# Memory attention's normalization on GpSimd, its weights loaded in an earlier stage, and cached keys scored in another order

## The chip, the cores and the metric

The kernel runs on one core of a Trainium2 chip, as one program. The metric is the time of one execution in microseconds (us) on the device. Engines are named TensorE (PE in the rows), VectorE (DVE), ScalarE (ACT), GpSimd (POOL) and SyncE (SP, which only starts transfers here). Matmuls write into eight banks of PSUM, 128 rows by 512 fp32 each.

## What is computed

One step of a hybrid decoder layer, in fp32: 4096 prompt tokens and 8 new tokens pass through one normalization and one wide projection, which feeds three groups of heads; their outputs are gated, projected back and added to the input. The change touches three places of it.

```python
def in_projection(x, g_norm, w_in, b_f):
    z = rmsnorm(x, g_norm) @ w_in         # cut into q, k, v, f, gate_a, u, gate_s, q_m, gate_m
    log_f = log_sigmoid(f + b_f)
...
def fox_attend(q, c_q, q_pos, k, v, c_k):  # prompt: 6 heads, causal; new tokens: against cached pages
    s = q @ k * HEAD_DIM ** -0.5 + c_q - c_k   # c: running sum of log_f
    return softmax(s, causal) @ v
...
def memory_attend(q, k, v):                # 4 heads of 64, 256 memory tokens
    s = q @ k * HEAD_DIM ** -0.5
    return softmax(s) @ v
```

## The kernel before, in words

The program is a chain of stages, each a block in which every engine has its own list of instructions in the order in which the code issues them; semaphores join the lists, and nothing reorders them. A stage opens when all engines have ended the one before.

**Input projection** (`project_prompt`). 8 blocks of 512 tokens. In each, the weight columns come in 8 segments (`SEGS`: q, k, v, ga, u, gs, qm, gm); SyncE loads a segment into one of two slots (`load_w`), VectorE splits it into a rounded and a rest part (`split`, L612 and L614, 1.5 or 1 MB), TensorE multiplies (L783, 24 matmuls for each of 24 outputs), ScalarE moves the result out and starts its store. In the last block (`last`) there is more: the 8 new tokens are projected after one output of each segment (L799) and their four partial sums added by VectorE (`new_tokens_sum`); the log forget gates are made (`gates_split`, `gates_scan`), summed along the tokens by two matmuls (L805, L807), negated (`gates_sums`), turned by TensorE (L812, L813) and stored (`gates_rows`); and 16 sets of cached keys (2 for each new token, four pages each) are multiplied with the queries and summed by VectorE (`past.scores`, L1855 and L1857). SyncE loads a set in `load_keys`, one transfer for the queries (L1844) and four pages (L1848), into one of two buffers, so a load waits for the set two before it. The tuple `KEYS_IN` says how many sets SyncE has issued after each `load_w`; weights and keys stand in one queue.

**Prompt attention** (`fox_prompt`). 6 heads, from 1091 to 2421 us. GpSimd sets a few constants at its start and is idle afterwards.

**Memory attention** (`memory_prompt`). First keys and values of the 256 memory tokens: SyncE loads the gains, the tokens and 2 MB of weights (L1610 to L1612), VectorE waits for all three (`loaded`), normalizes, and TensorE turns and multiplies (L1741, L1746, L1751). Then 8 blocks of 512 queries, in pairs, 4 tiles of 128 queries each, 32 tiles in all. A tile: TensorE makes the scores of 4 heads into two banks (`scores`, L1762); VectorE takes the maxima (`prepare`, L1667, one for each bank); ScalarE makes the exponentials with their sums (L1726, 4 heads); VectorE inverts the sums (L1675) and normalizes (`normalize`, L1679, 4 heads); TensorE transposes (L1778, 2 for each head); VectorE copies the result out of PSUM (`take`, L1687, two copies). After 4 tiles TensorE multiplies with the values (L1789, 8 matmuls that the profile shows as 16) and VectorE multiplies with the gate (L1703). Scores have two pairs of banks and exponentials two buffers, each used by every second tile. The order on TensorE and VectorE is written out:

```python
# TensorE, tile t                          # VectorE, tile t
if t + 1 < NT: scores(i, j, t + 1)         normalize(i, j, t)
...transposes of tile t...                 if t + 1 < NT: prepare(i, j, t + 1)
                                           take(i, j, t)
```

At the end of a block TensorE makes the first scores of the next block and then the value matmuls; VectorE takes the first maxima of the next block and then gates. GpSimd's only instruction in the stage is the reciprocal root for two columns (L1636).

Of the kernel before, what the change touches and what calls it, by code (L numbers as in the profile page):

```python
# [415 lines left out]
def project_prompt(nc, c, x_prompt, w_in, g_norm, k_out, v_out, ssm_c, a, o, past):  # L416
# [40 lines left out]
    with ExitStack() as s:  # L457
# [35 lines left out]
        KEYS_IN = (0, 2, 2, 6, 10, 14, 16)  # L493
# [111 lines left out]
        def _(dve):  # L605
# [65 lines left out]
            def gates_rows():  # L671

                dve.wait_ge(f_pe, 3)
                dve.tensor_copy(c_rows[:, 0, :], c.bank[0][:, 0:P]).then_inc(f_dve, 1)
                dve.tensor_copy(c_rows[0:NF * FT - P, 1, :], c.bank[0][0:NF * FT - P, P:2 * P]).then_inc(f_dve, 1)
                dve.tensor_copy(c.lfs[:], lf[0:8, FT, :])

# [31 lines left out]
            def body(tb, j, last):  # L709
                if not last:  # L710
                    squares(tb + 1)
                if last:
                    new_tokens_turned()
                    new_tokens_sum(0)
                split(tb, 2)
                if not last:
                    normalize(tb + 1)
                for si in range(3, NSEG):
                    if last:
                        new_tokens_sum(si - 2)  # L720
                        if si >= 4:
                            past.scores(dve, 4 * si - 14, keys)
                            past.scores(dve, 4 * si - 13, keys)
                    if last and si == NSEG - 1:
                        gates_scan()
                    split(tb, si)
                    if last and si < NSEG - 1:
                        past.scores(dve, 4 * si - 12, keys)
                        past.scores(dve, 4 * si - 11, keys)
                    if last and si == NSEG - 2:  # L730
                        gates_split()
                    if not last and si - 1 in TURN_SEGS:
                        for k in range(2):
                            low(tb + 1, 1 - j, 2 * TURN_SEGS.index(si - 1) + k)
                if last:
                    new_tokens_sum(NSEG - 2)
                    gates_sums()
# [12 lines left out]
        def _(pe):  # L750
# [15 lines left out]
            def body(tb, j, last):  # L766
                pe.wait_ge(lo_done, KD * (tb + 1))
                for n, (si, m) in enumerate(outs):
# [40 lines left out]
                    if last and si == NSEG - 1 and m == 0:  # L809
                        pe.wait_ge(f_dve, F_NEG)  # L810
                        negc = c.negc[:].rearrange("p h t -> p (h t)")
                        pe.transpose(c.bank[0][:, 0:P], negc[:, 0:P], c.ident[:]).then_inc(f_pe, 1)  # L812
                        pe.transpose(c.bank[0][0:NF * FT - P, P:2 * P], negc[:, P:NF * FT], c.ident[:]).then_inc(f_pe, 1)  # L813
# [4 lines left out]
        def _(act):  # L818
# [15 lines left out]
            def body(tb, j, last):  # L834
                fm = tm = 0
                for n, (si, m) in enumerate(outs):
# [45 lines left out]
                    if last and n + 1 == seg_end[NSEG - 3]:  # L882
# [14 lines left out]
def fox_prompt(nc, c, k_out, v_out):  # L897
# [87 lines left out]
    with ExitStack() as s:  # L985
# [148 lines left out]
        def _(pool):  # L1134
# [430 lines left out]
def memory_prompt(nc, c, mem, g_mem, w_kv, mk_out, mv_out):  # L1565
# [5 lines left out]
    with ExitStack() as s:  # L1571
# [6 lines left out]
        x = sb("mem_x", [P, MT, D])  # L1578
        w = sb("mem_w", [P, KD, 2 * WM])
        gm = sb("mem_g", [P, KD])  # L1580
# [12 lines left out]
        loaded, step, powed, pe1 = sem("mem_loaded"), sem("mem_step"), sem("mem_powed"), sem("mem_pe")  # L1593
# [14 lines left out]
        def _(sp):  # L1608
            with nc.allow_non_contiguous_dma(reason="1024 gains"):
                sp.dma_start(gm[:], g_mem.rearrange("o (k p) -> p (o k)", p=P)).then_inc(loaded, 16)  # L1610
            sp.dma_start(x[:], mem.rearrange("o (t p) d -> p (o t) d", p=P)).then_inc(loaded, 16)
            sp.dma_start(w[:], w_kv.rearrange("o (k p) n -> p (o k) n", p=P)).then_inc(loaded, 16)  # L1612

# [19 lines left out]
        @block.gpsimd  # L1633
        def _(pool):
            pool.wait_ge(step, MT + 1)
            pool.tensor_tensor(rstd[:], rin[:], c.minus_half[:, 0:MT], ALU.pow).then_inc(powed, 1)  # L1636

        @block.vector
        def _(dve):
            dve.sem_inc(og_done, 2 * NHP)  # L1640
            dve.sem_inc(pt_done, 4 * NT)
            dve.sem_inc(norm_done, 2 * NT * NM)
            dve.wait_ge(loaded, 48)
# [27 lines left out]
            def normalize(i, j, t):  # L1671

                n = 4 * j + t
                dve.wait_ge(exp_done, at(2 * NT * NM, i, NM * (n + 1)))
                dve.reciprocal(rtot[:, t % 2, :], tot[:, t % 2, :]).then_inc(r_done, 1)  # L1675
                dve.wait_ge(r_done, 8 * i + n + 1)
                dve.wait_ge(tr_done, at(32, i, 4 * (n - 1)))
                for h in range(NM):
                    dve.tensor_scalar(pn[:, t % 2, h, :], p[:, t % 2, h, :], rtot[:, t % 2, h:h + 1], None,  # L1679
                                      ALU.mult).then_inc(norm_done, 1)  # L1680
# [9 lines left out]
            def body(i, last):  # L1690
                for j in range(2):
                    for t in range(NT):
                        normalize(i, j, t)
                        if t + 1 < NT:
                            prepare(i, j, t + 1)
                        take(i, j, t)
                    if not (last and j == 1):
                        prepare(i + j, 1 - j, 0)
                    dve.wait_ge(q_in[j], 32 * (i + 1))
                    dve.wait_ge(o_stored[j], at(16, i, 0))  # L1700
                    for m in range(NHP):
                        dve.wait_ge(o_done, 2 * NHP * i + NHP * j + m + 1)
                        dve.tensor_tensor(og[:, j, m, :], c.bank[6 + m][:], gate[:, j, m, :], ALU.mult  # L1703
                                          ).then_inc(og_done, 1)

            prepare(0, 0, 0)
            with dve.Fori(0, NB // 2 - 1) as i:
                body(i, False)
            body(NB // 2 - 1, True)
# [24 lines left out]
        def _(pe):  # L1734
# [32 lines left out]
            def body(i, last):  # L1767
                for j in range(2):
                    for t in range(NT):
                        if t + 1 < NT:  # L1770
                            scores(i, j, t + 1)
                        n = 4 * j + t
# [8 lines left out]
                    if not (last and j == 1):  # L1781
                        scores(i + j, 1 - j, 0)
# [836 lines left out]
def build(nc, a, o):  # L2619
# [16 lines left out]
    with ExitStack() as s:  # L2636
# [18 lines left out]
        with nc.cleanup_on_exit():  # L2655
            fox_prompt(nc, c, o["k_prompt"], o["v_prompt"])
        memory_prompt(nc, c, a["mem_prompt"], a["g_mem"], a["w_mem_kv"], o["memk_prompt"], o["memv_prompt"])
# [36 lines left out]
```

## Time and profile before

| | |
|---|---|
| median of 3 runs | 3414.58 us (3405.83 to 3418.07) |
| the profiled execution | 3408.44 us, its span 3406.4 us |
| busy: TensorE, VectorE, ScalarE, GpSimd | 92%, 59%, 29%, 20% |
| mean granted TensorE clock | 0.951 of full |

The rows of the profile are of one execution, and times in them count from the start of its span. A row of a timeline gives start, duration, engine, line, operation, output and inputs, how many instructions it merges, and in brackets the idle time before it with what ended it. Busy time of TensorE counts an instruction until the end that is modelled for it. The clock is given as a share of full speed: 1.00 is 2.4 GHz, 0.50 is 1.2 GHz. Spans on GpSimd are rough.

### The profile page before, as it was taken

The numbers are of one execution on the slowest core, as the hardware profiler recorded it, in microseconds if no ns is written. First come the engines' busy times: TensorE is split into PE (matmuls) and PEld (weight loads), VectorE is DVE, ScalarE is ACT, GpSimd is POOL, SyncE is SP. The second block draws the span as 40 slices with busy tenths as digits, with TensorE's granted clock in tenths as the row PEclk, the third lists the DMA queues.
The fourth block names the chain that finished last, engine by engine and source line by source line (L and its number), as shares of the span: only waits on it lengthen the run. The fifth ranks groups of instructions, "written<-read, shape, count | busy, mean of one in ns | idle before, by whom it ended". The sixth has DMA issues, their size and how long they took to land. (4 is left out here: it accounts for less than half of the span.)

```text
span 3406.4 us, 43038 instructions
## 1 busy us (share of the span) xinstructions
PE 3137.2 (92%) x14908; PEld 2121.3 (62%) x14908; DVE 2003.0 (59%) x3301; ACT 988.5 (29%) x1969; POOL 695.6 (20%) x1307
## 2 busy tenths in 40 slices
PE   7999999999996999999999999999676896599998
PEld 6888888888775545454554454544343553388886
DVE  6434434434366887877778778786377564534443
ACT  1111111111112445444454444544233111122221
POOL 3474875875780000000000000000000000000000
PEclk9999999999997999999999999999877787699999
DMA  6545545545476202001020010100211786344541
GB/s 197 174 144 193 181 151 190 188 145 190 135 233 173 50 15 47 21 24 40 19 47 22 21 43 19 31 18 4 71 62 56 202 224 200 95 131 125 151 136 60
DMA packets 363217, 359.88 MB, mean 106 GB/s; under 512 B 178052, under 2 KB 305772, under 8 KB 363012
## 3 DMA queue, kind: packets, MB, share of 16 engines
q1 hardware_dynamic: 296226, 264.36, 27.0%
q10 hardware_dynamic: 61872, 74.09, 6.4%
q0 software_dynamic: 4928, 18.96, 1.4%
q8 instruction: 111, 1.82, 0.2%
q14 instruction: 80, 0.66, 0.1%
HBM read 257.61 MB, written 99.61 MB: 105 GB/s over the span
## 5 line engine op out<-in xcount | busy, mean ns | idle before, releaser
L1332 ACT ACTIVATE p<-bank,ncol 128x512 f32<-128x512 f32 (+1 forms) x864 | 532.7, 653 | 691.7 <-PE bank L1495 467.7
L1186 DVE TENSOR_REDUCE pm<-bank 128x1 f32<-128x512 f32 (+2 forms) x864 | 525.4, 640 | 198.3 <-PE bank L1425 155.4
L783 PE MATMUL bank<-xhi,whi 128*128 128x512 f32 x1024 | 412.2, 403 | 15.9 <-DVE wlo L614 14.8
L783 PE MATMUL bank<-xhi,wlo 128*128 128x512 f32 x1024 | 405.8, 396 | 0.0
L783 PE MATMUL bank<-xlo,whi 128*128 128x512 f32 x1024 | 404.8, 395 | 0.0
L1445 PE MATMUL bank<-p,v_tok 128*64 128x512 f32 (+2 forms) x1728 | 402.6, 572 | 0.9 <-ACT o_parts L1313 0.5
L1494 PE MATMUL bank<-qhi,kst 128*128 128x512 f32 (+1 forms) x864 | 375.3, 434 | 6.7 <-ACT p L1332 5.4
L1425 PE MATMUL bank<-kone,qone 66*128 66x512 f32 (+2 forms) x864 | 338.7, 409 | 19.5 <-DVE pm L1186 15.3
L1495 PE MATMUL bank<-qlo,kone 65*128 65x512 f32 (+1 forms) x864 | 328.5, 380 | 0.0
L1494 PEld LDWEIGHTS bank<-qhi,kst 128*128 128x128 f32 x864 | 163.3, 189 | 209.8 <-issue 128.2
L612 DVE CAST whi<-wraw 128x3072 fp32r<-128x3072 f32 (+2 forms) x64 | 106.6, 1665 | 293.9 <-PE bank L783 275.5
L1221 DVE TENSOR_TENSOR p_pairs<-p 128x512 f32<-128x512 f32 (+2 forms) x432 | 256.2, 623 | 33.7 <-ACT p L1332 33.0
L1636 POOL TENSOR_TENSOR mem_rstd<-mem_rin,minus_half 128x2 f32<-128x2 f32 x1 | 0.7, 726 | 1342.9 <-DVE mem_rin L1648 1342.9
L783 PEld LDWEIGHTS bank<-xhi,whi 128*128 128x128 f32 x1024 | 193.8, 189 | 63.1 <-DVE wlo L614 16.5
L783 PEld LDWEIGHTS bank<-xhi,wlo 128*128 128x128 f32 x1024 | 193.6, 189 | 45.5
L783 PEld LDWEIGHTS bank<-xlo,whi 128*128 128x128 f32 x1024 | 194.3, 190 | 42.7
L1445 PEld LDWEIGHTS bank<-p,v_tok 128*64 128x64 f32 x1728 | 116.8, 136 | 167.0 <-issue 118.8
L1425 PEld LDWEIGHTS bank<-kone,qone 66*128 66x128 f32 x864 | 165.9, 195 | 81.9 <-DVE pm L1186 50.3
L614 DVE TENSOR_TENSOR wlo<-wraw,whi 128x3072 fp32r<-128x3072 f32 (+2 forms) x64 | 203.3, 3177 | 2.2
L2592 PE MATMUL bank<-wo_hi,mx_hi 128*128 128x512 f32 x512 | 203.1, 397 | 0.8 <-DVE wo_raw L2510 0.8
L292 POOL TENSOR_TENSOR st_part<-st_part,sp_turns 128x64 f32<-128x64 f32 (+3 forms) x360 | 196.7, 546 | 28.2
L2592 PE MATMUL bank<-wo_lo,mx_hi 128*128 128x512 f32 x512 | 200.3, 391 | 0.0
(396 smaller groups left out, 4840.2 us busy)
## 6 DMA issues: line engine op xcount, KB each, us to landing
wraw<-in_w_in SPq DMA_DIRECT2D x40, 1536.0 KB, 7.2
x_tok<-in_x_prompt SPq DMA_DIRECT2D x32, 512.0 KB, 5.5
wraw<-in_w_in SPq DMA_DIRECT2D x16, 1024.0 KB, 5.8
gate_t<-fstage ACTq DMA_DIRECT2D x64, 256.0 KB, 2.8
mx_x<-in_x_prompt SPq DMA_DIRECT2D x32, 512.0 KB, 3.7
out_y_prompt<-mx_xo ACTq DMA_DIRECT2D x32, 512.0 KB, 4.1
wraw<-in_w_in SPq DMA_DIRECT2D x8, 1560.0 KB, 8.3
ssm_consts<-st_part POOLq DMA_DIRECT2D x12, 1024.0 KB, 5.4
```

The source lines that it names most:

```text
L292: self.done(self.pool.tensor_tensor(out, x, y, op))
L612: dve.tensor_copy(hi, raw).then_inc(whi_done, 1)
L614: dve.tensor_tensor(wlo[:, slot, :, 0:w], raw, hi.bitcast(F32), ALU.subtract).then_inc(wlo_done, 1)
L783: mm = pe.matmul(dst, lhsT, rhs, start=(k == 0 and ws is whi and xs is xhi), stop=(k == KD - 1 and ws is wlo))
L1186: dve.tensor_reduce(pm[:, b % 2, r, ch:ch + 1], c.bank[XB + n % NPRE][:, 0:w], AX.X, ALU.max).then_inc(pre_max, 1)
L1221: dve.tensor_tensor(out[:, q1:512], p[:, n % PS, q1:512], p[:, (n + 1) % PS, q1:512], ALU.add).then_inc(paired, 1)
L1332: act.activation(p[:, n % PS, q0:512], c.bank[score_bank[n]][:, q0:512], ACT.Exp, bias=ncol[:, KG * r + i:KG * r + i + 1]).then_inc(ex, 1)
L1425: mm = pe.matmul(bank[:, 0:w], qone[:, b % QS, q], kone[:, 512 * ch:512 * ch + w], start=True, stop=True)
L1445: pe.matmul(c.bank[OB][rows, q0:512], v[:, KG * r + i, :], p[:, (n0 + i) % PS, q0:512], start=(r == 0 and q0 == 0), stop=(r == b and i >= ...
L1494: pe.matmul(bank[:, q0:512], kst[:, j * P:(j + 1) * P], qhi[:, b % QS, q0:512], start=True, stop=False)
L1495: mm = pe.matmul(bank[:, q0:512], kone[0:HD + 1, j * P:(j + 1) * P], qlo[0:HD + 1, b % QS, q0:512], start=False, stop=True)
L2592: mm = pe.matmul(c.bank[4 + 2 * (t % 2) + h][:], ms_[:, j, k, t * P:(t + 1) * P], ws_[:, k, 512 * h:512 * (h + 1)], start=(k == 0 and ws_ ...
```

## The change

In memory attention the four normalizing passes of a tile move from VectorE to GpSimd, each waiting for the tile's reciprocal and for the transposes of the tile two before. VectorE takes the maxima of the next tile ahead of the reciprocal of this one. The first scores and maxima of the next block are put ahead of the last tile's transposes and reciprocal, and the gating of a block moves into the first tile of the next block, between reciprocal and copies. The three loads of the stage are issued by GpSimd in prompt attention, into memory that both stages share. In the last projection block the key sets are loaded and scored at other places (`KEYS_IN`, `key_scores`), the gates are split after segment gs, scanned after segment qm's split and summed after the last split, the cumulative matmuls move from behind qm to behind gs, and bank 1 takes the turned rows in place of bank 0, for which the last two projections of new tokens get a wait each.

```diff
-        KEYS_IN = (0, 2, 2, 6, 10, 14, 16)
+        KEYS_IN = (0, 2, 6, 10, 12, 14, 16)
...
+            def key_scores(i):
+                past.scores(dve, 2 * i, keys)
+                past.scores(dve, 2 * i + 1, keys)
...
                 split(tb, 2)
+                if last:
+                    key_scores(0)
...
                 for si in range(3, NSEG):
                     if last:
                         new_tokens_sum(si - 2)
-                        if si >= 4:
-                            past.scores(dve, 4 * si - 14, keys)
-                            past.scores(dve, 4 * si - 13, keys)
+                        if si < 5:
+                            key_scores(2 * si - 5)
+                    split(tb, si)
                     if last and si == NSEG - 1:
+                        gates_sums()
+                    if last:
+                        key_scores(2 if si == 3 else si)
+                    if last and si == NSEG - 3:
+                        gates_split()
+                    if last and si == NSEG - 2:
                         gates_scan()
-                    split(tb, si)
-                    if last and si < NSEG - 1:
-                        past.scores(dve, 4 * si - 12, keys)
-                        past.scores(dve, 4 * si - 11, keys)
-                    if last and si == NSEG - 2:
-                        gates_split()
...
+                        if si >= NSEG - 2:
+                            pe.wait_ge(f_dve, F_NEG if si == NSEG - 2 else F_ROWS)
...
-                    if last and si == NSEG - 2 and m == 1:
+                    if last and n + 1 == seg_end[NSEG - 3]:
                         pe.wait_ge(f_dve, F_SCAN)
-                        pe.wait_ge(sx_evac, SXQ * (NSEG - 1))
+                        pe.wait_ge(sx_evac, SXQ * (NSEG - 3))
...
+            load_memory(nc, c, pool, a["mem_prompt"], a["g_mem"], a["w_mem_kv"])
...
+def load_memory(nc, c, engine, mem, g_mem, w_kv):
+    with nc.allow_non_contiguous_dma(reason="1024 gains"):
+        engine.dma_start(c.mem_g[:], g_mem.rearrange("o (k p) -> p (o k)", p=P)).then_inc(c.mem_loaded, 16)
+    engine.dma_start(c.mem_x[:], mem.rearrange("o (t p) d -> p (o t) d", p=P)).then_inc(c.mem_loaded, 16)
+    engine.dma_start(c.mem_w[:], w_kv.rearrange("o (k p) n -> p (o k) n", p=P)).then_inc(c.mem_loaded, 16)
...
+            for i in range(NB // 2):
+                for j in range(2):
+                    for t in range(NT):
+                        n = 4 * j + t
+                        pool.wait_ge(r_done, 8 * i + n + 1)
+                        pool.wait_ge(tr_done, at(32, i, 4 * (n - 1)))
+                        for h in range(NM):
+                            pool.tensor_scalar(pn[:, t % 2, h, :], p[:, t % 2, h, :], rtot[:, t % 2, h:h + 1], None,
+                                               ALU.mult).then_inc(norm_done, 1)
...
-            dve.wait_ge(loaded, 48)
+            dve.wait_ge(c.mem_loaded, 48)
...
-                        normalize(i, j, t)
                         if t + 1 < NT:
                             prepare(i, j, t + 1)
+                        elif not (last and j == 1):
+                            prepare(i + j, 1 - j, 0)
+                        invert(i, j, t)
+                        if t == 0 and not (is_first and j == 0):
+                            gated(i + j - 1, 1 - j)
                         take(i, j, t)
...
                         if t + 1 < NT:
                             scores(i, j, t + 1)
+                        elif not (last and j == 1):
+                            scores(i + j, 1 - j, 0)
...
-                    if not (last and j == 1):
-                        scores(i + j, 1 - j, 0)
```

How the change moves instructions, at three places. First VectorE in memory attention, tiles inside a block, before (mem_nmax are the maxima, mem_rtot the reciprocal, mem_pn the normalized exponentials, mem_pt the copies):

```order
L1675 RECIPROCAL mem_rtot<-mem_tot 128x4
L1676 ISA
L1677 REGISTER_ALU
L1679 TENSOR_SCALAR mem_pn<-mem_p,mem_rtot 128x256 x4
L1666 ISA
L1667 TENSOR_REDUCE mem_nmax<-bank 128x2
L1666 REGISTER_ALU
L1667 TENSOR_REDUCE mem_nmax<-bank 128x2
L1686 REGISTER_ALU
L1687 COPY mem_pt<-bank 128x4x128 x2
```

And now, for the first two tiles of the stage:

```order
L1687 TENSOR_REDUCE mem_nmax<-bank 128x2 x4
L1696 RECIPROCAL mem_rtot<-mem_tot 128x4
L1703 COPY mem_pt<-bank 128x4x128 x2
L1687 TENSOR_REDUCE mem_nmax<-bank 128x2 x2
L1696 RECIPROCAL mem_rtot<-mem_tot 128x4
L1703 COPY mem_pt<-bank 128x4x128 x2
```

The passes are gone from this list, and the maxima of the next tile stand ahead of the reciprocal in place of behind it.

Second, TensorE in memory attention, a tile inside a block of the change (mem_kt and mem_q: scores; ident and mem_pn: transposes):

```order
L1783 MATMUL bank<-mem_kt,mem_q 128x256 x4
L1797 REGISTER_ALU
L1799 REGISTER_ALU
L1801 MATMUL bank<-ident,mem_pn 128x128 x2
L1797 REGISTER_ALU
L1801 MATMUL bank<-ident,mem_pn 128x128 x2
L1797 REGISTER_ALU
L1799 REGISTER_ALU
L1801 MATMUL bank<-ident,mem_pn 128x128 x2
L1797 REGISTER_ALU
L1801 MATMUL bank<-ident,mem_pn 128x128 x2
L1783 MATMUL bank<-mem_kt,mem_q 128x256 x4
```

Inside a block this is the order of before, line for line: scores of the next tile, then the transposes of this one. Only at a block's end have scores moved.

Third, VectorE in the last projection block of the change, from the split of segment v to the split of ga (whi and wlo: the two parts of the weights; x_tok and past_qk: a set of cached keys; zq and zst: sums of the new tokens):

```order
L612 CAST whi<-wraw 128x3120
L614 TENSOR_TENSOR wlo<-wraw,whi 128x3120
L1876 TENSOR_TENSOR x_tok<-x_tok 128x1536
L1878 TENSOR_REDUCE past_qk<-x_tok 128x24
L1876 TENSOR_TENSOR x_tok<-x_tok 128x1536
L1878 TENSOR_REDUCE past_qk<-x_tok 128x24
L630 TENSOR_TENSOR zq<-zq 8x2x384
L634 TENSOR_TENSOR zst<-zq 8x384
L1876 TENSOR_TENSOR x_tok<-x_tok 128x1536
L1878 TENSOR_REDUCE past_qk<-x_tok 128x24
L1876 TENSOR_TENSOR x_tok<-x_tok 128x1536
L1878 TENSOR_REDUCE past_qk<-x_tok 128x24
```

Before, the first set of keys stood behind the split of ga, and four sets between any two later splits; now four stand ahead of ga and four ahead of u, and two behind each later split.

## Rows read from the trace of the kernel before

**Rows 1.** The page, busy time of each engine.

```profile
PE 3137.2 (92%) x14908; PEld 2121.3 (62%) x14908; DVE 2003.0 (59%) x3301; ACT 988.5 (29%) x1969; POOL 695.6 (20%) x1307
```

**Rows 2.** Busy time by windows: window, its length, each engine, granted clock, transfers.

```profile
930.00:1088.00 158.00, 134.85 (x674) 106.09 (x672) 102.13 (x77) 32.26 (x65) 75.98 (x114) 0.91 0.69 209
...
2464.00:2640.00 176.00, 127.29 (x630) 73.50 (x626) 130.97 (x304) 65.26 (x256) 0.00 (x0) 0.76 0.17 57
2516.00:2524.00 8.00, 5.06 (x24) 3.62 (x22) 6.58 (x18) 3.04 (x13) 0.00 (x0) 0.50 0.00 0
```

**Rows 3.** Timeline of one tile of memory attention, VectorE.

```profile
2533.70 0.18 DVE L1675 RECIPROCAL mem_rtot<-mem_tot 128x4 f32<-128x4 f32 x1 [0.35 <-ACT mem_p L1726]
2533.91 1.14 DVE L1679 TENSOR_SCALAR mem_pn<-mem_p,mem_rtot 128x256 f32<-128x256 f32 x4
...
2537.79 0.18 DVE L1675 RECIPROCAL mem_rtot<-mem_tot 128x4 f32<-128x4 f32 x1 [0.35 <-ACT mem_p L1726]
```

**Rows 4.** Timeline, first and last reciprocal of the stage's 32.

```profile
2466.48 0.18 DVE L1675 RECIPROCAL mem_rtot<-mem_tot 128x4 f32<-128x4 f32 x1 [1.54 <-ACT mem_p L1726]
...
2628.87 0.18 DVE L1675 RECIPROCAL mem_rtot<-mem_tot 128x4 f32<-128x4 f32 x1 [0.35 <-ACT mem_p L1726]
```

**Rows 5.** GpSimd's operations with a scalar, lines 295 and 396: minimum, median, maximum ns.

```profile
L295 POOL TENSOR_SCALAR v_fi<-v_t,sgn x2: 342/347/352, 64.2 to 64.6; 128x24 f32<-128x24 f32 x2
...
L295 POOL TENSOR_SCALAR nai<-ai,sgn x1: 827/827/827, 90.6 to 90.6; 128x216 f32<-128x216 f32 x1
L295 POOL TENSOR_SCALAR uc<-uc x1: 373/373/373, 92.1 to 92.1; 128x216 f32<-128x216 f32 x1
...
L396 POOL TENSOR_SCALAR st_part<-c_ri,sgn x6: 449/451/452, 225.0 to 896.4; 128x64 f32<-128x64 f32 x6
```

**Rows 6.** Timeline of memory attention, its start and one block turn.

```profile
2462.48 2.00 PE L1762 MATMUL bank<-mem_kt,mem_q 64*128 64x256 f32 x16 [0.78 <-DVE mem_kt L1660]
2463.65 1.29 DVE L1667 TENSOR_REDUCE mem_nmax<-bank 128x2 f32<-128x512 f32 x2 [1.22 <-PE bank L1762]
...
2542.10 1.14 DVE L1679 TENSOR_SCALAR mem_pn<-mem_p,mem_rtot 128x256 f32<-128x256 f32 x4
...
2542.58 1.97 PE L1778 MATMUL bank<-ident,mem_pn 128*128 128x128 f32 x8 [2.13 <-DVE mem_pn L1679]
...
2544.48 2.08 PE L1762 MATMUL bank<-mem_kt,mem_q 64*128 64x256 f32 x8
2544.58 0.69 DVE L1687 COPY mem_pt<-bank 128x512 f32<-128x512 f32 x1 [0.16 <-PE bank L1778]
...
2546.48 4.74 PE L1789 MATMUL bank<-mem_pt,mem_kv 128*64 128x512 f32 x16
2546.58 1.29 DVE L1667 TENSOR_REDUCE mem_nmax<-bank 128x2 f32<-128x512 f32 x2 [1.31 <-PE bank L1762]
```

**Rows 7.** Timeline, the opening of memory attention.

```profile
2425.14 0.38 SPq L1610 DMA_DIRECT2D mem_g<-in_g_mem  x1
...
2436.94 1.23 DVE L1645 CUSTOM_DVE_ANT_0 mem_junk<-mem_x 128x1024 bf16<-128x1024 f32 x1 [15.93 <-DMA mem_w<-in_w_mem_kv]
```

**Rows 8.** The last projection block: TensorE's waits, key sets, and landing of pages.

```profile
1011.29 4.04 SPq L1848 DMA_DIRECT2D x_tok<-in_cache_k  x4
...
1022.40 0.80 PE L783 MATMUL bank<-xhi,whi 128*128 128x512 f32 x1 [8.68 <-DVE wlo L614]
...
1047.14 0.80 PE L783 MATMUL bank<-xhi,whi 128*128 128x512 f32 x1 [4.33 <-DVE wlo L614]
...
1048.79 1.75 DVE L1857 TENSOR_REDUCE past_qk<-x_tok 128x24 f32<-128x1536 f32 x1
...
1069.06 1.01 PE L805 MATMUL bank<-small,upper 128*128 128x192 f32 x2 [7.90 <-DVE small L664]
...
1072.52 0.79 PE L783 MATMUL bank<-xhi,whi 128*128 128x512 f32 x1 [1.82 <-DVE wlo L614]
...
x_tok<-in_cache_k SPq DMA_DIRECT2D x64, 192.0 KB, 3.1
```

More of the change, by code:

```diff
@@ L808, in body @@
                                   skip_group_check=True).then_inc(f_pe, 1)
-                    if last and si == NSEG - 1 and m == 0:
+                    if last and si == NSEG - 2 and m == 1:
                         pe.wait_ge(f_dve, F_NEG)
+                        pe.wait_ge(sx_evac, SXQ * (NSEG - 2))
                         negc = c.negc[:].rearrange("p h t -> p (h t)")
-                        pe.transpose(c.bank[0][:, 0:P], negc[:, 0:P], c.ident[:]).then_inc(f_pe, 1)
-                        pe.transpose(c.bank[0][0:NF * FT - P, P:2 * P], negc[:, P:NF * FT], c.ident[:]).then_inc(f_pe, 1)
+                        pe.transpose(c.bank[1][:, 0:P], negc[:, 0:P], c.ident[:]).then_inc(f_pe, 1)
+                        pe.transpose(c.bank[1][0:NF * FT - P, P:2 * P], negc[:, P:NF * FT], c.ident[:]).then_inc(f_pe, 1)
             blocks(pe, body)
@@ L881, in body @@
                                           ).then_inc(z_stored[si % 2], 16)
-                    if last and n + 1 == seg_end[NSEG - 3]:
+                    if last and n + 1 == seg_end[NSEG - 4]:
                         act.wait_ge(f_dve, 3)
@@ L1608, in _ @@
         def _(sp):
[L1609 to L1612, printed above, removed]
             def load(i, j):
@@ L1669, in prepare, with invert @@
                                       negate=True).then_inc(max_done, 1)
-            def normalize(i, j, t):
+            def invert(i, j, t):
                 n = 4 * j + t
                 dve.wait_ge(exp_done, at(2 * NT * NM, i, NM * (n + 1)))
+                dve.wait_ge(norm_done, at(2 * NT * NM, i, NM * (n - 1)))
                 dve.reciprocal(rtot[:, t % 2, :], tot[:, t % 2, :]).then_inc(r_done, 1)
[L1676 to L1680, printed above, removed]
             def take(i, j, t):
@@ L1688, in take, with gated, body @@
                                     c.bank[4 + b][:].rearrange("p (h k q) -> p h k q", h=2, k=MT)).then_inc(pt_done, 1)
-            def body(i, last):
+            def gated(i, j):
+                dve.wait_ge(q_in[j], 32 * (i + 1))
+                dve.wait_ge(o_stored[j], at(16, i, 0))
+                for m in range(NHP):
+                    dve.wait_ge(o_done, 2 * NHP * i + NHP * j + m + 1)
+                    dve.tensor_tensor(og[:, j, m, :], c.bank[6 + m][:], gate[:, j, m, :], ALU.mult).then_inc(og_done, 1)
+            def body(i, is_first, last):
                 for j in range(2):
                     for t in range(NT):
-                        normalize(i, j, t)
                         if t + 1 < NT:
                             prepare(i, j, t + 1)
-                        take(i, j, t)
-                    if not (last and j == 1):
[L1698 to L1704, printed above, removed]
-            prepare(0, 0, 0)
-            with dve.Fori(0, NB // 2 - 1) as i:
-                body(i, False)
-            body(NB // 2 - 1, True)
+                        elif not (last and j == 1):
[3 more added lines that the diff above has]
+                            gated(i + j - 1, 1 - j)
+                        take(i, j, t)
+            prepare(0, 0, 0)
+            body(0, True, False)
+            with dve.Fori(1, NB // 2 - 1) as i:
+                body(i, False, False)
+            body(NB // 2 - 1, False, True)
+            gated(NB // 2 - 1, 1)
         @block.scalar
@@ L1780, in body @@
                             tr.then_inc(tr_done, 1)
-                    if not (last and j == 1):
-                        scores(i + j, 1 - j, 0)
                     pe.wait_ge(pt_done, at(4 * NT, i, 2 * (4 * j + NT)))
```

27 lines of the change are left out of this document (14 added, 13 removed).

## The prediction

> **What bounds the kernel now.** I read the page first, then the busy time by windows, then the timeline inside two of those windows. Over the whole run TensorE is the bound: 92% busy [rows 1]. The change touches two stretches where it is not. In the last block of the input projection (930 to 1088 us) TensorE is busy 134.85 of 158 us, at a granted clock of 0.91 of full. In memory attention (2464 to 2640 us) TensorE has 127 us of work in 176, VectorE 131, ScalarE 65 and GpSimd none [rows 2]: no engine is full, so a round of waits sets the pace. A third place is the gap ahead of memory attention.
>
> One tile of that round [rows 3]: the reciprocal starts at 2533.70, the four normalizing passes follow on VectorE (1.14 us), then the two maxima, which release ScalarE's four exponentials; for the last of these VectorE waits 0.35, and the next reciprocal starts at 2537.79. So a tile takes 4.09 us, and the scores of the next tile lie in their banks long before. The first and last reciprocals, 2466.48 and 2628.87 [rows 4], enclose 31 intervals: 24 inside a block at 4.09 (98.2 us) and 7 block turns with the other 64.2 us, 9.2 each.
>
> **Memory attention: the new round.** The 128 normalizing passes leave VectorE (32 x 1.14 = 36 us of its time) for GpSimd. What matters is who then waits for whom. VectorE's order becomes maxima(t+1), reciprocal(t), copies(t), and TensorE's inside a block stays scores(t+1), transposes(t). So reciprocal(t+1) stands behind maxima(t+2); these need scores(t+2), which TensorE does only behind transposes(t), and the last of these needs the last GpSimd pass of tile t. Exponentials drop out of the round, but scores and both maxima come into it, and every pass is in it at GpSimd's price.
>
> The price of a pass is the open cost: no row shows 128x256 with a scalar per partition on GpSimd. Four rows stand near [rows 5]. With a scalar per partition it took 347 ns for 24 columns, 451 ns for 64 (six of six within 449 to 452) and 827 ns for 216: a straight line, 2.5 ns a column above 0.29 us. The same operation with constants instead took 373 ns for 216. The line gives 0.29 + 256 x 2.5 ns = 0.93 us a pass; the constant form scaled up gives 0.41; the floor I allow is VectorE's own pace, 1.14 us for four [rows 3]. I take 0.93, since those rows are the very form that the change issues: x = 3.7 us for four passes. The Trainium skill, GPSIMD Engine Reference, section Engine selection, says that a one-input operation on GpSimd runs at roughly line rate; with that page's 1.2 GHz this would be 0.21 us a pass, an estimate, and the whole change would come out near the faster rival below. The 827 ns row of this trace speaks against it for this form, the 373 ns row nearly for it.
>
> The rest of a plain tile [rows 6]: reciprocal to first pass 0.25; last pass to TensorE 0.1; the last head's two transposes 0.5 at the low clock (8 in 1.97), half that at the high; from the start of scores to the first maximum 2.10 at the low clock (2544.48 to 2546.58) or 1.17 at the high (2462.48 to 2463.65); two maxima 1.2 (1.29, the next instruction entering a little before their end). That is 4.15 + x low, 3.0 + x high. Which clock: between 2516 and 2524, with TensorE busy 5 of 8 us, the grant stayed at 0.50, the 1.2 GHz level [rows 2]; over the whole stage it is 0.76. The new round leaves TensorE idler still, so I take one tile in three high: 3.77 + x.
>
> A block turn: 0.25 + x, then 2.0 until the last copy is done (passes end 2543.24, second copy ends 2545.27), 4.74 for the 16 value matmuls, and, because scores(1) of the next block stand behind them and reciprocal(0) behind maxima(1), another 1.17 + 1.2: 9.36 + x [rows 6]. Scores(0), now put ahead of the last transposes, are early but release nothing here. The gating of the old block now stands between reciprocal(0) and copies(0) of the new one, under its passes; without that cover its two products, each as wide as a copy (0.69 [rows 6]), would cost 1.4 a turn.
>
> Sum: 24 x 3.77 + 7 x 9.36 + 31x = 156.0 + 31x, against 162.4; the last tile adds x - 1.1. So the stage changes by 32x - 7.5 us: **+111** at x = 3.7. Ends: +92 with the clock high throughout (32x - 26), +127 with it low (32x + 8).
>
> **The early loads.** Now the loads are issued at 2425.14, and VectorE begins at 2436.94, after 15.9 us without work that end with the weights [rows 7]. In the change GpSimd's queue issues them right after its few constants at the start of prompt attention, 1.3 ms ahead. VectorE can begin when the stage opens: **-11.8**. Queries then have the queues to themselves and are needed 20 us later. The 3.2 MB fall among prompt attention's first loads of keys and queries instead; bounds 0 and 11.8 (all of it ahead of them), taken +1, as those loads are issued first. The semaphore clean-up between the stages moves behind memory attention: 0. It exists once on either side.
>
> **The last projection block.** TensorE waits there for VectorE's weight splits and gate sums: 8.68 us at 1022.4, 4.33 at 1047.1, 7.90 at 1069.1, 1.82 at 1072.5 [rows 8], 22.7 in all, because up to four cached key sets are scored between two splits. A set costs VectorE about 3.5 us, and on the sync queue about 5 us of issue (4.04 for its four pages, the queries' row ahead of them) and 3.1 to land; its load waits for the set two before it [rows 8]. The weight loads stand in that queue behind key loads, so I walked both lists forward. New: sets 0 and 1 scored at 950 to 958, 2 and 3 by 970, the "ga" split by 975 (TensorE wants it at 976), sets 4 to 7 by 995, the "u" split by 1001 (wanted at 995: **a new wait of 5 to 8 us**), the "gs" split by 1015 (wanted 1021), "qm" by 1028 (1040), "gm" by 1042 (1053); the cumulative sums are ready 2 us before TensorE asks. Added waits before the last two sample projections are met by 3 and 5 us. So 22.7 becomes 5 to 8, with one slow restart in place of three: **-18**, ends -24 (no wait left) and -8 (each key load 1 us slower, as the queue is asked for the same bytes in less time).
>
> **Total** against the profiled execution (3408.44, its span 3406.4): +111 - 11.8 + 1 - 18 = +82, that is 3490.5. That run lies 6.1 below the median of 3414.58; put on the median, **3497**. Its own range, from the ends: 3471 to 3534.
>
> **Rivals.**
> *GpSimd keeps pace (faster).* If four passes took VectorE's 1.14 us, TensorE would be busy over half of each round and could hold the high clock: 32 x 1.14 - 26 = +10.5, total -18, **3396**. For it: the 373 ns row, and VectorE freed of 36 us. Against: the three rows with a scalar per partition. The sign turns at x = 1.7 at the high clock, 1.1 at the low-high mix; VectorE's freed time alone gives nothing, since it was not full.
> *The constant form's price.* 0.41 a pass, x = 1.64: +45 mixed or +26 high, total +17 to -2, **about 3422**, no change that can be told.
> *Half-way.* 0.65 a pass, x = 2.6 (code that overlaps neighbouring passes, or a slope that flattens): +76, total +47, **3462**.
> *The respacing turns against itself.* The "u" split slips further, 20 us in place of 5 to 8, a new wait about as long as the old sum: this part gives 0, total +100, 3515; the sign is the forecast's.
> *The change does not do what it says.* "Next tile's scores first" is already true inside a block; the order of the instructions shows it moves only at the turns. This is in the forecast.
>
> **How the numbers follow.** Forecast 0.72 with the respacing rival 0.04, half-way 0.07, constant form 0.10, faster 0.07. A measurement of this kernel can tell about 0.5%, 17 us. Slower by more than that: 0.72 + 0.04 + 0.07 = 0.83, of which 0.01 goes to no change for the half-way case at the high clock: 0.82. Within: 0.10 + 0.01 = 0.11. Faster: 0.07. The range runs from 3430, between the constant form and half-way, to 3530: it leaves out the faster rival, most of the constant form and the upper few per cent.
>
> **What would show it.** Right: a normalizing pass on GpSimd near 0.9 us; 7 to 8 us between reciprocals inside a block and about 13 at a turn; GpSimd busy some 119 us in the stage; TensorE's clock there below the 0.76 of now; VectorE's start 12 us nearer to the stage's opening; one wait before "u" and no others in the last block, which ends near 1068. Wrong: passes at 0.3 to 0.5 us, or reciprocals 4 to 5 us apart, or GpSimd starting tile t+1 while tile t is still being transposed, which would mean that the round is not closed as I say.

## The result and the profile after

The change makes the kernel slower: 3515.94 us median of 4 runs (3513.26 to 3519.73), against 3415.44 (3405.83 to 3418.07) for the kernel before. The ratio is 1.0297, 95% interval 1.0278 to 1.0316; 100.5 us more, where 82 were forecast. The time lies in the predicted range; the parts of the sum did not all come out as written, and the runs below say why for all but some 6 us behind the changed stages.

The page of the changed kernel, busy time of each engine (before: [rows 1]):

```profile
PE 3194.1 (91%) x14908; PEld 2128.1 (61%) x14908; DVE 1971.2 (56%) x3173; ACT 988.6 (28%) x1969; POOL 816.9 (23%) x1438
```

GpSimd has 121 us more and VectorE 32 us less. TensorE does the same 14908 matmuls in 57 us more, at a mean granted clock of 0.932 where it was 0.951. Busy time by windows (window, length, each engine with its count, granted clock, share of transfers, GB/s), the last projection block, memory attention whole, and two stretches inside it, to be held against [rows 2]:

```profile
930.00:1067.00 137.00, 129.59 (x673) 102.84 (x671) 102.97 (x77) 32.33 (x65) 79.57 (x114) 0.98 0.80 241
2441.00:2738.00 297.00, 184.43 (x624) 80.12 (x624) 96.33 (x175) 64.81 (x256) 115.85 (x128) 0.59 0.10 34
2560.00:2568.00 8.00, 4.88 (x19) 2.47 (x20) 2.83 (x6) 2.04 (x8) 3.62 (x4) 0.50 0.31 115
2568.00:2576.00 8.00, 4.89 (x18) 2.48 (x20) 2.89 (x6) 2.04 (x8) 3.62 (x4) 0.50 0.00 0
```

The projection block does its 130 us of TensorE work in 137 us at a clock of 0.98, where it took 158 at 0.91. Memory attention stands at 0.59 where it stood at 0.76; in plain tiles the grant is 0.50, the 1.2 GHz level.

GpSimd's pass, its line by itself (minimum, median, maximum ns, first and last start):

```profile
L1656 POOL TENSOR_SCALAR mem_pn<-mem_p,mem_rtot x128: 912/922/926, 2443.1 to 2729.5; 128x256 f32<-128x256 f32 x128
its engine sat idle before it (us, times) until:
  DVE mem_rtot L1696: 197.7, 32
```

GpSimd works 118 us there (128 x 0.922) and waits 198, each of the 32 times for the reciprocal. Timeline of one plain tile, the answer to [rows 3]:

```profile
2563.26 0.17 DVE L1696 RECIPROCAL mem_rtot<-mem_tot 128x4 f32<-128x4 f32 x1
...
2563.52 3.62 POOL L1656 TENSOR_SCALAR mem_pn<-mem_p,mem_rtot 128x256 f32<-128x256 f32 x4 [4.25 <-DVE mem_rtot L1696]
...
2566.37 1.51 PE L1801 MATMUL bank<-ident,mem_pn 128*128 128x128 f32 x4 [0.28 <-POOL mem_pn L1656]
...
2567.82 2.08 PE L1783 MATMUL bank<-mem_kt,mem_q 64*128 64x256 f32 x8
...
2569.93 1.29 DVE L1687 TENSOR_REDUCE mem_nmax<-bank 128x2 f32<-128x512 f32 x2 [1.31 <-PE bank L1783]
...
2571.13 0.17 DVE L1696 RECIPROCAL mem_rtot<-mem_tot 128x4 f32<-128x4 f32 x1
```

The round is closed as forecast: reciprocal, four passes, last transposes, scores, maxima, next reciprocal, each behind the one ahead, 7.87 us. A turn, the answer to [rows 6]:

```profile
2579.00 0.17 DVE L1696 RECIPROCAL mem_rtot<-mem_tot 128x4 f32<-128x4 f32 x1
...
2584.48 6.14 PE L1810 MATMUL bank<-mem_pt,mem_kv 128*64 128x512 f32 x16 [0.86 <-DVE mem_pt L1703]
...
2590.56 1.13 PE L1783 MATMUL bank<-mem_kt,mem_q 64*128 64x256 f32 x8
...
2592.93 0.17 DVE L1696 RECIPROCAL mem_rtot<-mem_tot 128x4 f32<-128x4 f32 x1
```

That is 13.9 us. The first and the last reciprocal of the stage, the answer to [rows 4]:

```profile
2442.86 0.18 DVE L1696 RECIPROCAL mem_rtot<-mem_tot 128x4 f32<-128x4 f32 x1 [0.35 <-ACT mem_p L1747]
...
2726.53 0.17 DVE L1696 RECIPROCAL mem_rtot<-mem_tot 128x4 f32<-128x4 f32 x1
```

Of the 31 intervals between them 23 are plain tiles of 7.87 to 7.90 us, 7 are turns of 13.9, and the last takes 5.27, as no scores of a further tile stand in it. Where the 105.1 us between the two spans (3511.5 and 3406.4) arose, from the same landmarks in either timeline:

| stretch | before | after | difference |
|---|---|---|---|
| start to the first key load of prompt attention | 1091.35 | 1070.42 | -20.9 |
| to the first load that the sync queue issues in memory attention | 1333.8 | 1342.7 | +8.9 |
| to the first reciprocal | 41.3 | 29.8 | -11.6 |
| to the 32nd reciprocal | 162.4 | 283.7 | +121.3 |
| to the end | 777.5 | 785.0 | +7.4 |

In the last line 1.6 us are the last tile and 1.2 the semaphore clean-up that now lies there. The other 4.6 lie in the stages behind memory attention, which no part of the change touches; over all thirteen traces their length varies from 762.6 to 768.4 us, and its cause stays open.

### The profile page after: what moved, and what is told of

It is laid out like the page before. It is cut to its first block and busy times, and to the rows that moved or that the text cites. A ratio compares the mean times of both kernels' runs of the same rounds, so it can differ in the third digit from the quotient of the medians.

```text
span 3511.5 us, 43010 instructions
## 1 busy us (share of the span) xinstructions
PE 3194.1 (91%) x14908; PEld 2128.1 (61%) x14908; DVE 1971.2 (56%) x3173; ACT 988.6 (28%) x1969; POOL 816.9 (23%) x1438
## 5 line engine op out<-in xcount | busy, mean ns | idle before, releaser
L1646 POOL TENSOR_TENSOR mem_rstd<-mem_rin,minus_half 128x2 f32<-128x2 f32 x1 | 0.7, 726 | 1337.2 <-DVE mem_rin L1668 1337.2
```

## The experiments

Theory: the new order closes a round in which every pass of GpSimd is paid in full, at a low clock; the early loads give their 11.8 us at the stage and cost most of it where they are issued; the respacing gives 21. Ratios are to the kernel before, run beside them (medians of 3413 to 3419 us).

**A pass by a constant** (e1).

```
-  pool.tensor_scalar(pn[:, t % 2, h, :], p[:, t % 2, h, :], rtot[:, t % 2, h:h + 1], None,
+  pool.tensor_scalar(pn[:, t % 2, h, :], p[:, t % 2, h, :], 0.0078125, None,
```

> The changed kernel, its GpSimd pass multiplying by a constant where it took the reciprocal from a scalar per partition: the probabilities are left undivided, everything waits as before. Theory (a closed round in which every pass is paid in full): from the rows with constants a pass falls from 0.92 to about 0.41 us, four from 3.62 to 1.64, so a plain tile falls from 7.87 to 5.8 us at the low clock and the run by 32 x 2.0 = 63 us, from 3516 to about 3453; more only if TensorE's clock rises with it (4.6 us a tile). Rival (the low clock and the turns hold the stage, GpSimd runs beside them): under 15 us gained, 3500 or more. If a pass costs 0.92 us with a constant too, nothing moves: 3516, and the price belongs to the size, not to the form of the scalar.

3506.08 us, ratio 1.0261 (1.0242 to 1.0281). The group of passes in its view of lines (count, busy us, mean ns, idle time before):

```profile
L1656 POOL TENSOR_SCALAR mem_pn<-mem_p 128x256 f32<-128x256 f32 x128 | 105.3, 848 | 197.7 <-DVE mem_rtot L1696 197.7
```

A pass fell by 74 ns, not by 510. So the last of the three readings is nearest: for this operation most of the price belongs to the size. 128 x 0.074 = 9.5 us, and the run gained 9.9. The time alone would also fit the rival (3500 or more). The timeline decides: a plain tile fell from 7.87 to 7.53 us, 0.34 for the 0.30 that its four passes lost, so each pass is on the path in full. The 373 ns row of [rows 5] told nothing about this operation; it is a multiplication and an addition of two constants in place, and why it is so short was not tried.

**The reciprocal ahead of the copies** (e2).

```
   if t + 1 < NT:
       prepare(i, j, t + 1)
+      invert(i, j, t + 1)
   elif not (last and j == 1):
       prepare(i + j, 1 - j, 0)
+      invert(i + j, 1 - j, 0)
-  invert(i, j, t)
   ...
   take(i, j, t)
   ...
   prepare(0, 0, 0)
+  invert(0, 0, 0)
```

> The changed kernel with one thing moved in VectorE's order: the reciprocal of tile t+1 stands ahead of the copies of tile t, right behind its maxima, not behind the maxima of tile t+2. All work is done. Theory (the order closes the round): GpSimd can begin tile t+1 while tile t is transposed; the longest chain (passes 3.62, last transposes 0.5, scores and first maximum 2.1, maxima 1.3, exponentials 1.4, reciprocal 0.5) now spans two tiles, so 4.2 to 4.7 us a plain tile, and a turn costs 7.4 us more than a tile: the 31 intervals go from 284 to 170 to 200 us, the run from 3516 to 3400 to 3430. Rival (GpSimd's 3.6 us a tile beside a slow TensorE is what costs, whatever the order): the round keeps over 7 us, 3500 or more.

3428.67 us, ratio 1.0035 (1.0018 to 1.0051): 87 us back for one moved instruction. The passes still take 922 ns. Two tiles and the turn behind them:

```profile
2509.92 3.62 POOL L1656 TENSOR_SCALAR mem_pn<-mem_p,mem_rtot 128x256 f32<-128x256 f32 x4 [1.89 <-DVE mem_rtot L1696]
...
2514.05 3.62 POOL L1656 TENSOR_SCALAR mem_pn<-mem_p,mem_rtot 128x256 f32<-128x256 f32 x4 [0.50 <-DVE mem_rtot L1696]
...
2518.24 3.62 POOL L1656 TENSOR_SCALAR mem_pn<-mem_p,mem_rtot 128x256 f32<-128x256 f32 x4 [0.57 <-PE bank L1803]
...
2530.19 3.62 POOL L1656 TENSOR_SCALAR mem_pn<-mem_p,mem_rtot 128x256 f32<-128x256 f32 x4 [8.34 <-DVE mem_rtot L1696]
```

In the second and third of these rows GpSimd is nearly the bound, 4.1 to 4.2 us a tile; other plain tiles take 5.3 to 5.6. Turns of 10.4 to 12.1 us remain, and the 31 intervals take 195.5 us. The rival, GpSimd's price in any order, falls.

**Two tiles ahead** (e3).

```
 (TensorE)
-  if t + 1 < NT:
-      scores(i, j, t + 1)
-  elif not (last and j == 1):
-      scores(i + j, 1 - j, 0)
+  if not (last and n + 2 >= 8):
+      scores(i + (n + 2) // 8, (n + 2) % 8 // NT, (n + 2) % NT)
 (VectorE, one step n of 8)
+  ahead(prepare, i, n + 2)        # this and invert while there is such a tile
+  take(i, n // NT, n % NT)
+  gated(...)        # behind the first tile of a block
+  ahead(invert, i, n + 2)
...                                # the first two tiles are begun ahead of the loop
```

> The changed kernel with its memory attention put two tiles ahead: TensorE does the scores of tile t+2 ahead of the transposes of tile t, VectorE goes maxima(t+2), copies(t), reciprocal(t+2), across block turns too. All work is done, GpSimd still normalizes. Theory (the order closes the round): now the busiest engine sets the pace, GpSimd with 14.6 us a block of four tiles or TensorE with 18.5 at the low clock; the 31 intervals take 113 to 143 us where they took 284, and 162 before the change. The run comes to 3345 to 3376, some 40 to 70 under the kernel before. Rival (GpSimd and VectorE get in each other's way when both work at once, so passes grow past 0.92 us): 5 us or more a tile, 3400 or more. Second rival (GpSimd is the wrong engine for this work in any order): over 3416.

3403.86 us, ratio 0.9968 (0.9957 to 0.9979): under the kernel before, but 28 us over the forecast range. The passes did not grow (median 924 ns), so the first rival falls too. The view of waits for 2448 to 2620 us (engine, line, releaser; us in total, times, longest) shows what took their place:

```profile
PE bank L1788 <- DMA mem_gate<-gate_t: 44.9, 6, 9.2
...
PEld bank L1788 <- DMA mem_gate<-gate_t: 7.1, 1, 7.1
```

TensorE asks for the queries of a block two tiles sooner, while their load still waits behind the store of the block that used the buffer, and one semaphore counts queries and gates together: 52 us in seven turns.

**Two tiles ahead, queries loaded as soon as their buffer is read** (e9, on top of e3; the gates get a semaphore of their own).

```
+  sp.wait_ge(s_done, 16 * i + 8 * (j + 1))
+  load_q(i + 1, j)
   store(i, j)
-  load(i + 1, j)
+  load_gate(i + 1, j)
```

> As the run two tiles ahead (3404 measured, with 52 us of TensorE waiting at the seven turns for a block of queries and gates), with the query load issued as soon as the scores of the block two earlier are done, and the gates apart from it behind the store. Theory (GpSimd is no bound once the order is open; the wait on the query buffer took its place): the 52 us go, the 31 intervals take 113 to 130 us where they took 172, the run comes to 3345 to 3362. Rival (another wait takes over at the turns: VectorE's maxima behind the 16 value matmuls, with GpSimd idle 4.5 us): over 3380.

3373.29 us, ratio 0.9878 (0.9858 to 0.9897): 42 us under the kernel before (its ratio, of 3415), 11 over the range. The 31 intervals take 138.9 us where before the change they took 162.4. The wait on queries is gone. In the view of waits for 2448 to 2600 us one sees that at the turns GpSimd waits, 4 us in the mean, for a reciprocal whose maxima stand behind the value matmuls, which is the rival in part:

```profile
ACT mem_p L1758 <- DVE mem_nmax L1693: 47.8, 13, 7.6
DVE mem_nmax L1693 <- PE bank L1794: 38.0, 13, 6.6
ACT mem_p L1758 <- POOL mem_pn L1662: 29.3, 17, 5.2
POOL mem_pn L1662 <- DVE mem_rtot L1702: 27.7, 7, 5.5
```

**The loop of before, the other two parts kept** (e4; GpSimd's loop goes, and VectorE's and TensorE's lists of the stage are again those of before).

> The changed kernel with the memory attention's loop of before (VectorE normalizes, scores of the next block behind the last transposes); early loads and the respaced keys stay. Theory (the loop alone made it slower, respacing gives 21, the early loads give 11.8 back at the stage and cost 10 at the opening of prompt attention): 3415 - 21 - 2 = 3392. By the terms on record (18, 11.8, 1) it would be 3386. Rival (the loop's loss is partly due to the other two parts): above 3405.

3390.12 us, ratio 0.9921 (0.9903 to 0.994). So the loop alone costs 3515.9 - 3390.1 = 126 us, and the other two parts give 25 to 27 together, near the forecast 3392.

**The last projection block alone** (e5; only the edits of the projection).

> The kernel before with the respaced keys and the moved gate sums of the last projection block alone. By the two traces the block ends 21 us earlier: ratio 0.994, 3415 to about 3394. By the term on record 18: 3397. Rival (what the block gains is given back in prompt attention, whose first loads then start earlier against the same stores): over 3408.

3395.11 us, ratio 0.9936 (0.9916 to 0.9957): 22 us, between 15 and 29. Nothing is given back. In the changed kernel the one wait that the prediction names is there, for the split of "u", 6.77 us long; beside it TensorE waits only 0.3 us there, for the cumulative sums:

```profile
1001.81 0.80 PE L788 MATMUL bank<-xhi,whi 128*128 128x512 f32 x1 [6.77 <-DVE wlo L614]
```

**The early loads alone** (e6), and **issued after the first head** (e7, on top of the run with the loop of before).

```
 (GpSimd's block of prompt attention; the second line in e7 only)
   load_memory(nc, c, pool, a["mem_prompt"], a["g_mem"], a["w_mem_kv"])
+  pool.wait_ge(pv, 2 * NMN)        # ahead of it
```

> The kernel before with the early loads of the memory weights alone, issued on GpSimd's queue at the start of prompt attention. Theory from the two traces: 11.8 us gained where memory attention opens, 9.8 lost where prompt attention opens (its first keys and queries share the queues with 3.2 MB): about 2 to 4 us net, 3412. By the terms on record (11.8 and 1): 3404. The trace tells which: in prompt attention's first 30 us the third piece of the keys would arrive about 10 us later than in the kernel before.

> As the run with the loop of before (respaced keys and early loads kept, 3390 measured), with the three loads issued once the first head of prompt attention is done, some 220 us later. Theory (the 9.8 us are contention with the first keys and queries alone): 3390 - 9 = 3381, with prompt attention as long as in the kernel before and the memory stage still opening without a wait. Rival (prompt attention is longer for another reason, the respaced block ahead of it or its semaphores): 3390.

Alone, they bring 3412.39 us, ratio 0.9983 (0.9973 to 0.9992), 3 to 9 us. Late, 3383.08 us, ratio 0.9905 (0.9879 to 0.993), which the times alone cannot tell from 0.9921. The timelines can. Early loads (e6) and late loads (e7), first load of the keys in prompt attention, and VectorE's start on their third piece:

```profile
1091.80 0.41 SPq L1111 DMA_DIRECT2D ktok<-out_k_prompt  x1
...
1113.70 0.83 DVE L1264 CAST khl<-ktok 128x1280 fp32r<-128x1280 f32 x1 [6.23 <-DMA ktok<-out_k_prompt]
```

```profile
1075.55 0.41 SPq L1119 DMA_DIRECT2D ktok<-out_k_prompt  x1
...
1091.15 0.81 DVE L1273 CAST khl<-ktok 128x1280 fp32r<-128x1280 f32 x1
```

VectorE starts on that piece 21.9 us behind the stage's first load, at the end of a wait for it, against 15.6 with no wait for it. In the changed kernel SyncE asks for the piece before GpSimd asks for the two large loads, and the piece is late all the same:

```profile
1070.42 0.41 SPq L1119 DMA_DIRECT2D ktok<-out_k_prompt  x1
...
1076.93 0.59 SPq L1119 DMA_DIRECT2D ktok<-out_k_prompt  x1
...
1077.33 0.71 POOL L1578 DMA_DIRECT2D mem_x<-in_mem_prompt  x1
...
1078.03 0.90 POOL L1579 DMA_DIRECT2D mem_w<-in_w_mem_kv  x1
...
1091.13 0.83 DVE L1272 CAST khl<-ktok 128x1280 fp32r<-128x1280 f32 x1 [5.04 <-DMA ktok<-out_k_prompt]
```

From the stage's first load to the first exponential the eight traces with early loads take 39.6 to 43.0 us, the five without or with late ones 32.6 to 32.9; the two groups do not touch. In the changed kernel the transfers run full there (1080 to 1090 us: a DMA share of 1.04 at 364 GB/s; in the same stretch before, 1101 to 1111 us, 1.02 at 184 GB/s), and in the next 10 us the granted clock is still 0.50 where it was 0.62 before. The whole way to memory attention takes 1344.6 us in the mean of the first group and 1337.2 of the second: 7 us, with a spread of 9 inside a group.

**The best order with late loads** (e10: e9 and e7 together).

> The run two tiles ahead with early queries (3373 measured), and the memory loads issued after the first head of prompt attention. Theory (the early loads delayed the first exponential of prompt attention by 7 to 10 us, and nothing else in it): 3373 - 8 = 3365. Rival (nothing to gain, the profiles' spread only): 3373.

3360.86 us, ratio 0.9855 (0.9838 to 0.9872): the fastest of all, 50 us under the kernel before and 155 under the change, with GpSimd still doing every pass. Against e9 the intervals overlap; the first exponential comes after 32.6 us where it came after 41.2. Against e7, which has the same projection block and the same late loads but the loop of before, the new loop brings 17 us by the ratios and 22 by the medians. No run put VectorE's passes into the order two tiles ahead, so how much of that is GpSimd's and how much the order's is not shown.

**One head of four on VectorE** (e11, on top of e10).

```
+  dve.wait_ge(r_done, 8 * i + n + 1)
+  dve.tensor_scalar(pn[:, t % 2, 0, :], p[:, t % 2, 0, :], rtot[:, t % 2, 0:1], None, ALU.mult).then_inc(norm_v, 1)
 (GpSimd)
-  for h in range(NM):
+  for h in range(1, NM):
```

> The run before this one (3365 expected) with the passes shared: VectorE normalizes the first head of each tile right behind its reciprocal, GpSimd the other three. Theory (with the order open GpSimd's 14.5 us a block sets the pace, and the exponentials wait for it to free their buffer, 29 us in the run with early queries): GpSimd falls to 2.8 us a tile, VectorE rises by 0.29, the 31 intervals from 139 to 115 to 130 us, 3341 to 3357. Rival (the turns with TensorE's 16 value matmuls set the pace): as the run without, 3365.

3373.18 us, ratio 0.9891 (0.9874 to 0.9907): 12 slower than without, both expectations missed. Windows of e10 and of e11 in the same 116 us:

```profile
2464.00:2580.00 116.00, 90.93 (x513) 50.21 (x511) 76.39 (x147) 51.79 (x208) 93.00 (x103) 0.91 0.24 82
```

```profile
2464.00:2580.00 116.00, 83.11 (x438) 43.15 (x436) 73.89 (x149) 46.91 (x184) 68.69 (x72) 0.83 0.23 77
```

GpSimd fell as meant, but the 24 plain intervals are no shorter for it: 3.3 to 3.6 us each but the first, 79.7 in all, where e10 has 77.2. The seven turns take 72.6 us where they took 58.2. TensorE now waits longer there for the copies ahead of the 16 value matmuls, and does these slowly. One turn of e10 and one of e11:

```profile
2494.00 3.65 PE L1820 MATMUL bank<-mem_pt,mem_kv 128*64 128x512 f32 x16 [1.30 <-DVE mem_pt L1710]
```

```profile
2514.94 5.81 PE L1830 MATMUL bank<-mem_pt,mem_kv 128*64 128x512 f32 x16 [3.14 <-DVE mem_pt L1716]
```

In e10 five of the eight blocks took 3.65 us and three 5.4 to 5.8; in e11 all eight took 5.2 to 6.2, seven of them after 2.2 to 3.1 us of waiting. The granted clock of the stretch fell from 0.91 to 0.83, and the 31 intervals took 152.3 us in e11 against 135.4 in e10. Why the copies come later was not tried.

**Transposes done twice** (e12, on the changed kernel).

```
-  for k in range(MT):
+  for k in list(range(MT)) * (2 if h < NM - 1 else 1):
       tr = pe.transpose(...)
```

> The changed kernel with the transposes of the first three heads of each tile done twice, the same values into the same banks, in the time in which TensorE waits for GpSimd's next pass (0.5 us more at the low clock in 0.92). All work is done. If TensorE stays at the low clock in the round nothing is gained and the repeats add at most 0.3 us a tile: 3516 to 3526. If the added work lifts the granted clock, a plain tile falls from 7.87 to about 6.6 to 6.9 us and a turn by some 3: 3465 to 3490, and the low clock is what the prediction's sum lacked.

3489.18 us, ratio 1.0232 (1.0213 to 1.025): 27 us less than the changed kernel by the medians and 22 by the ratios, by more work. The window of the stage, and a turn with its value matmuls:

```profile
2441.00:2718.00 277.00, 179.81 (x841) 109.41 (x839) 99.20 (x178) 65.06 (x256) 115.88 (x128) 0.77 0.11 39
```

```profile
2510.62 3.65 PE L1810 MATMUL bank<-mem_pt,mem_kv 128*64 128x512 f32 x16 [0.86 <-DVE mem_pt L1703]
```

The window also holds the end of the work ahead of the tiles. Between the first and the last reciprocal alone, with 186 more transposes in the trace, TensorE is busy 168.4 us where it was 175.9, at a clock of 0.76 in place of 0.59, and the 31 intervals take 257.8 us in place of 283.7. The turns took 11.4 to 11.5 us where they took 13.9; plain tiles took 7.1 to 7.9, most of them above the 6.6 to 6.9 that were expected, and the run came to the upper end of its range. So the low clock itself was a cost of the closed round, 22 to 27 us of it at the clock that the repeats brought.

## Why the prediction was right, and where its terms were off

**The mechanism.** The closed round stands as written, link by link. It is shown by e2, which breaks one link and takes back 87 us at an unchanged price of a pass, and by e1, where 0.30 us off the four passes is 0.34 us off a plain tile. The loop alone costs 126 us (e4).

**The price of a pass.** 0.93 us taken, 0.92 measured, from the straight line through three rows of the same form; four take 3.62, against x = 3.7. The constant form's rival does not exist for this operation (848 ns); its 0.41 us was itself a little low, as 373 ns for 216 columns in proportion gives 0.44 for 256. The Trainium skill, GPSIMD Engine Reference, section Engine selection, has a one-input operation at roughly line rate, from which the prediction estimated 0.21 us; at 0.92 the measurement decides against it.

**The clock: the step that was mis-sized.** "I take one tile in three high: 3.77 + x" went into the +111, with ends of +92 and +127. Measured: 121.3 in the 31 intervals and 1.6 in the last tile, 123, near the low end of the clock. None of the 23 plain tiles was faster than 7.87 us (4.25 + 3.62, where the low-clock sum said 4.15 + x). The last interval, counted as one more plain tile, took 5.27 us, which hides about 2 us of the miss. At the turn the value matmuls took 6.14 us, where the prediction took 4.74 from a row that was itself of mixed clock; the turn's other terms came out within half a us. The granted clock was 0.50 in the first 3 us of those matmuls, 0.66 in the other 3 and 1.00 behind them, where the next scores took 1.13 us. The prediction said "the new round leaves TensorE idler still" and then took the old mix all the same. e12 shows that the clock is a cost of its own, and its sign. The faster rival had let TensorE hold the high clock; no row bore that out, and the prediction's own had it busy 5 of 8 us at 0.50 [rows 2].

**The early loads.** -11.8 at the stage came out as -11.6. The price "taken +1, as those loads are issued first" failed, though the order of issue was as it says for the piece that came late: the third piece of the keys was asked for 0.4 and 1.1 us ahead of GpSimd's two large loads, and VectorE had it 14.2 us later. GpSimd's load of the tokens, asked for behind it, landed 5.9 us after its issue: to be issued first did not mean to land first. The first exponential was 7 to 10 us late; the bound of 11.8 held.

**The projection block.** -18 taken, -20.9 in the trace, -22 alone (e5): the new wait is at "u", 6.8 us in the 5 to 8 foreseen, and the end came at 1067 for 1068. The cumulative sums, foreseen 2 us early, came 0.3 us late.

**The chances.** The sum against its own profiled run was +82 and came to +105: memory +12, loads +8, block -3, and 6 behind the stage, for which no term stood (the clean-up, 1.2 of them, was put at 0). The sign never hung on these.

## What to carry to other kernels

Moving work to a slower engine costs what the order makes of it: the same 0.92 us passes stood in a loop that cost 126 us, 87 of which came back by moving one reciprocal, and in one that was 17 to 22 us faster than the old loop when two tiles were in flight (e10 against e7). Before an offload, follow the round once through all engines' program orders and ask which instruction of the next tile stands behind the last result of this one; then ask which buffer the longer reach will wait for next. Loads that are taken off one stage's opening should not be put into another's: here that gave back 7 to 10 of the 11.6 us.

## What was not expected of the hardware

TensorE's clock answered to added work: with the repeats of e12 it was granted 0.76 of full in place of 0.59 over the 31 intervals, and the kernel became faster. In e11 it went the other way: with work taken off GpSimd, TensorE waited 2 to 3 us ahead of the value matmuls in seven of eight blocks, and in none of the eight did these run at the high clock throughout. In e10 three of eight were slow as well, after waits no longer than those of the other five; what decided there was not tried.

In e11 GpSimd's first pass of a tile took 1.08 us in 28 of the 32 tiles, where it took 0.92 elsewhere; VectorE's pass, 0.35 us where four took 1.14 before [rows 3], had begun 0.06 us ahead of it:

```profile
2515.37 0.35 DVE L1708 TENSOR_SCALAR mem_pn<-mem_p,mem_rtot 128x256 f32<-128x256 f32 x1
2515.43 1.08 POOL L1664 TENSOR_SCALAR mem_pn<-mem_p,mem_rtot 128x256 f32<-128x256 f32 x1 [0.91 <-DVE mem_rtot L1705]
```

The Trainium skill, SBUF — State Buffer, section Who interferes with whom, names a port pair that VectorE and GpSimd share under an exclusive lock. The 0.16 us agree with some interference, but are less than the 0.29 us of overlap that a full block would add; whether VectorE's pass takes that pair is not shown here.
